# x in two leading transfers, and the attention bias laid out on the host, in a hybrid decoder layer

**Trace summary.** One profiled execution on the slowest core, in us unless ns is written; L12 is line 12 of the kernel. 1 busy time (PEld: TensorE's weight loads), 2 busy tenths in 40 slices (PEclk: granted clock), 3 DMA queues, 4 the chain that ended last, 5 costly groups with the idle time before them and its releaser, 6 DMA issues.

```text
span 234.3 us, 6229 instructions; the slowest of 8 cores (229.6 to 234.3 us)
## 1 busy us (share of the span) xinstructions
PE 194.1 (83%) x2635; PEld 182.1 (78%) x2635; DVE 165.3 (71%) x231; ACT 145.4 (62%) x218; POOL 86.0 (37%) x98
## 2 busy tenths in 40 slices
PE   4698489849996799559678879999999999989860
PEld 4377478859996799459577779999999999978850
DVE  2371996377985399754666699999999977675724
ACT  5332661596755596825635698888888675575510
POOL 7400430679997319856921000000000044132712
PEclk9679999967999999958999999999999999999995
DMA  6999989999997999999702979999999999998002
GB/s 148 262 289 349 258 169 224 317 330 338 273 92 157 318 269 336 331 345 334 270 14 88 337 186 287 271 326 325 338 327 324 341 337 278 306 355 259 5 3 95
DMA packets 19076, 59.81 MB, mean 255 GB/s; under 512 B 2297, under 2 KB 4481, under 8 KB 19048
## 3 DMA queue, kind: packets, MB, share of 16 engines
q1 hardware_dynamic: 18296, 58.33, 82.6%
q0 software_dynamic: 608, 1.05, 1.8%
q10 hardware_dynamic: 144, 0.03, 0.1%
HBM read 58.50 MB, written 0.91 MB: 253 GB/s over the span
## 4 chain that ended last, share of the span: by engine, by line
DVE 25%; DMA 25%; PE 19%; issue 9%; POOL 8%; ACT 6%; SPq 5%; DVEq 0%; ACTq 0%; POOLq 0%
DVE w_lo L612 18%; DMA ring<-in_weights 16%; DMA bias_by_distance<-by_dist 5%; PE ps L876 4%; PE ps L878 4%; PE ps L877 4%; DMA x<-in_x_t 4%; ACT w_hi L439 3%; POOL mix L381 2%; SPq L291 2%; POOL sq L393 2%; POOL total L389 2%; PE ps L885 2%; POOL mix_p L377 2%; DVE large L820 2%
## 5 line engine op out<-in xcount | busy, mean ns | idle before, releaser
L439 ACT ACTIVATE w_hi<-ring 128x1024 f16<-128x1024 f32 (+1 forms) x69 | 96.6, 1407 | 25.7 <-DMA ring<-in_weights 25.1
L876 PE MATMUL ps<-x_own,w_hi 128*128 128x136 f16 (+1 forms) x400 | 73.8, 225 | 10.7 <-issue 7.6
L612 DVE SCALAR_TENSOR_TENSOR w_lo<-ring,w_hi 128x2048 f16<-128x2048 f32 x29 | 66.2, 2287 | 10.7 <-ACT w_hi L439 10.7
L877 PE MATMUL ps<-x_own,w_hi 128*128 128x136 f16 (+1 forms) x400 | 73.5, 224 | 0.0
L878 PE MATMUL ps<-x_own,w_lo 128*128 128x136 f16 (+1 forms) x400 | 73.5, 224 | 0.0
L603 DVE SCALAR_TENSOR_TENSOR w_lo<-ring,w_hi 128x1024 f16<-128x1024 f32 x40 | 51.4, 1297 | 23.1 <-ACT w_hi L439 22.9
L876 PEld LDWEIGHTS ps<-x_own,w_hi 128*128 128x128 f16 x400 | 39.4, 99 | 14.0 <-issue 9.5
L876 PE MATMUL ps<-large,w_hi 128*128 128x136 f16 x256 | 45.8, 223 | 2.6 <-DVE w_lo L612 2.6
L877 PE MATMUL ps<-large,w_hi 128*128 128x136 f16 x256 | 45.8, 223 | 0.0
L878 PE MATMUL ps<-large,w_lo 128*128 128x136 f16 x256 | 45.8, 223 | 0.0
L877 PEld LDWEIGHTS ps<-x_own,w_hi 128*128 128x128 f16 x400 | 39.5, 99 | 0.1
(11 more groups left out here) (178 smaller groups left out, 332.1 us busy)
## 6 DMA issues: line engine op xcount, KB each, us to landing
ring<-in_weights SPq DMA_DIRECT2D x106, 512.0 KB, 13.2
x<-in_x_t SPq DMA_DIRECT2D x4, 264.0 KB, 5.5
large<-bias_by_distance SPq DMA_DIRECT2D x2, 512.0 KB, 11.2
out_y_t<-h SPq DMA_DIRECT2D x2, 272.0 KB, 2.4
inv_cnt<-in_inv_count POOLq DMA_DIRECT2D x1, 272.0 KB, 12.3
w_grp<-in_w_pool_grp POOLq DMA_DIRECT2D x1, 256.0 KB, 13.3
kx_t<-in_k_cache_t POOLq DMA_DIRECT2D x1, 64.0 KB, 9.9
v_cache<-in_v_cache POOLq DMA_DIRECT2D x1, 64.0 KB, 9.8
```

The lines of the kernel that those rows point to most:

```text
L439: act.activation(w_hi[:, i % PAIRS:i % PAIRS + count, :], ring[:, n % SLOTS:n % SLOTS + count, :], ACT.Copy, scale=W_SCALE).then_inc(hi_r, ...
L612: dve.scalar_tensor_tensor(out=w_lo[:, i:i + 2, :], in0=ring[:, q:q + 2, :], scalar=W_SCALE, in1=w_hi[:, i:i + 2, :], op0=ALU.mult, op1=AL ...
L876: pe.matmul(out, wh, ah, start=first, stop=False)
L877: pe.matmul(out, wh, al, start=False, stop=False)
```

**Old kernel.**

| of the page | |
|---|---|
| PE busy | 194.1 us, 83% |
| DVE busy | 165.3 us, 71% |
| ACT busy | 145.4 us, 62% |
| POOL busy | 86.0 us, 37% |
| DMA | 59.81 MB, mean 255 GB/s |
| `ring<-in_weights` x106 | 512 KB each, 13.2 us from issue to landing |
| `x<-in_x_t` x4 | 264 KB each, 5.5 us |
| `large<-bias_by_distance` x2 | 512 KB each, 11.2 us |
| ACT `w_hi`, idle before | 25.7 us, 25.1 of it ended by `ring<-in_weights` |

**Reference program.**

```python
u = rms_norm(x, g_pre) @ w_in + b_in                  # q, k, v, up, ga, gp
s = einsum(q, k) * HEAD_DIM ** -0.5 + bias            # bias = table[bucket(dist)], 256 keys per block
s = where(valid, s, NEG_INF)                          # 0 <= dist < 128, and no key before position 0
p = softmax over [s, sink];  o = p @ v
z = (mean of the last 2, 4, 8, 16 rows of up - up) @ w_grp * scale
m = sigmoid(ga) * (o @ w_attn_up) + sigmoid(gp) * (z @ w_pool_up)
h = x + rms_norm(m @ w_out, g_post_mix)
f = square(relu(rms_norm(h, g_pre_mlp) @ w_mlp_up)) @ w_mlp_down
y = h + rms_norm(f, g_post_mlp)
```

**Modification.** x comes in two transfers of four feature tiles instead of four of two; SyncE waits for the first of them before it issues weights, and GpSimd waits for the second before it issues the small inputs. The product of table and one-hot, its copies, the scratch tensor and the reads from it are gone; the bias is laid out on the host for each core and is read in one transfer after unit 5, the decoding sequence's in another. ScalarE takes the squares of a half of x before its scalings.

```diff
-            for i in range(4):
-                sp.dma_start(x[:, 2 * i:2 * i + 2, :], I["x_t"][:, 2 * i:2 * i + 2, :]).then_inc(x_in[i], 16)
+            for i in range(2):
+                four = slice(KD // 2 * i, KD // 2 * (i + 1))
+                sp.dma_start(x[:, four, :], I["x_t"][:, four, :]).then_inc(x_in[i], 16)
+            sp.wait_ge(x_in[0], 16)
             for n in range(N_UNITS):
...
-                if n == DIST_OUT_AFTER:
-                    sp.wait_ge(dist_r, 1)
-                    sp.dma_start(dist_dram, by_dist[:, :, :]).then_inc(dist_out, 16)
-                if n == BIAS_IN_AFTER:
-                    sp.wait_ge(dist_out, 16)
-                    for c in range(2):
-                        sp.dma_start(bias[:, :, c * WIN:(c + 1) * WIN], bass.AP(tensor=dist_dram.tensor, offset=c * (FY + WIN),
-                                     ap=[[1, P], [2 * FY, HEADS], [1, WIN]])).then_inc(bias_in, 16)
-                    sp.dma_start(bias_s[:, :], bass.AP(tensor=dist_dram.tensor, offset=FY + WIN - T_NEW,
-                                 ap=[[2 * FY, HEADS], [1, T_NEW], [1, KXW]])).then_inc(bias_s_in, 16)
+                if n == BIAS_AFTER:
+                    sp.dma_start(bias.rearrange("p h n -> p (h n)"), I["bias"]).then_inc(bias_in, 16)
+                    sp.dma_start(bias_s[:, :], I["bias_s"]).then_inc(bias_s_in, 16)
...
-            pool.dma_start(table[:, :], I["rel_bias_table"]).then_inc(tab_in, 16)
-            pool.dma_start(onehot[:, :], I["bucket_onehot"]).then_inc(tab_in, 16)
             pool.memset(eps[:, :], EPS).then_inc(const, 1)
-            pool.memset(by_dist[:, :, :], NEG).then_inc(const, 1)
...
+            pool.wait_ge(x_in[1], 16)
             pool.dma_start(sink[:, :], I["attn_sinks"].to_broadcast([P, HEADS])).then_inc(sink_in, 16)
...
-            for i in range(KD // 2):
-                act.wait_ge(x_in[i], 16)
-                act.activation(sq[:, 2 * i:2 * i + 2, :], x[:, 2 * i:2 * i + 2, :], ACT.Square).then_inc(sq_r, 1)
-                act.activation(gx[:, 2 * i + 1, :], x[:, 2 * i + 1, :], ACT.Copy, scale=column(V_GPRE + 2 * i + 1)).then_inc(gx_odd, 1)
+            for half in range(2):
+                act.wait_ge(x_in[half], 16)
+                both = range(KD // 4 * half, KD // 4 * (half + 1))
+                for i in both:
+                    act.activation(sq[:, 2 * i:2 * i + 2, :], x[:, 2 * i:2 * i + 2, :], ACT.Square).then_inc(sq_r, 1)
+                for i in both:
+                    act.activation(gx[:, 2 * i + 1, :], x[:, 2 * i + 1, :], ACT.Copy, scale=column(V_GPRE + 2 * i + 1)).then_inc(gx_odd, 1)
...
-            dve.wait_ge(dist_p, 1)
-            dve.wait_ge(const, 4)
-            dve.tensor_copy(by_dist[:, 1, WIN:2 * WIN], ps[0:HEADS, 4, 0:WIN])
-
-            dve.tensor_scalar(by_dist[:, 0, WIN:2 * WIN], ps[0:HEADS, 4, 0:WIN], column(V_PAST_NEG, HEADS), None, ALU.add)\
-                .then_inc(dist_r, 1)
...
-            pe.wait_ge(tab_in, 32)
-            pe.matmul(ps[0:HEADS, 4, 0:WIN], table[:, :], onehot[:, :], start=True, stop=True).then_inc(dist_p, 1)
...
+def bias_rows(table, dist, hidden_keys=0):
+
+    by_dist = np.concatenate([table[[bucket_of(d) for d in range(WIN)]], np.full((1, HEADS), NEG, np.float32)])
+    place = np.where((dist >= 0) & (dist < WIN), dist, WIN)
+    place[:, :hidden_keys] = WIN
+    return by_dist[place]
```

More of the change, by code:

```diff
@@ L60 @@
 C_OWN = C_BLK - PAST
-FY = 3 * P
 U_K, U_V, U_Q = 0, 1, 2
@@ L95 @@
 V_PS = V_GPOST2 + KD
-V_PAST_NEG = V_PS + PT_
-V_PAST = V_PAST_NEG + 1
+V_PAST = V_PS + PT_
 NVEC = V_PAST + 1
@@ L103 @@
 S_ALL = S_PS + PT_
-DIST_OUT_AFTER, BIAS_IN_AFTER = 5, 10
+BIAS_AFTER = 5
 ROT = 3
@@ L163, in build @@
         v_new = sb("v_new", [T_NEW, KVW])
-        table = sb("table", [BUCKETS, HEADS])
-        onehot = sb("onehot", [BUCKETS, WIN])
-        by_dist = sb("by_dist", [HEADS, 2, FY])
         large = sb("large", [P, 3, HEADS * 2 * WIN])
@@ L206, in build @@
         ps = ctx.enter_context(nc.psum_tensor("ps", [P, 8, 512], f32))
-        dist_dram = nc.dram_tensor("bias_by_distance", [HEADS, 2, FY], f32).ap()
-        x_in = [sem(f"x_in{i}") for i in range(4)]
+        x_in = [sem(f"x_in{i}") for i in range(2)]
         hi_r, lo_r, scaled_r = sem("weights_high"), sem("weights_low"), sem("columns_scaled")
@@ L217, in build @@
         w_in = [sem(f"w_in{i}") for i in range(SLOTS)]
-        vec_in, tab_in, sink_in, cnt_in, state_in, kc_in, vc_in, grp_in = (
-            sem(n) for n in ("vec_in", "table_in", "sink_in", "count_in", "state_in", "kcache_in", "vcache_in", "grp_in"))
-        dist_out, bias_in, bias_s_in = sem("dist_out"), sem("bias_in"), sem("bias_s_in")
+        vec_in, sink_in, cnt_in, state_in, kc_in, vc_in, grp_in = (
+            sem(n) for n in ("vec_in", "sink_in", "count_in", "state_in", "kcache_in", "vcache_in", "grp_in"))
+        bias_in, bias_s_in = sem("bias_in"), sem("bias_s_in")
         const, unit_done = sem("const"), sem("unit_done")
@@ L223, in build @@
         sq_r, sq_add, sums, rooted, rs_r, xn_r = (sem(n) for n in ("squares", "squares_added", "sums", "rooted", "rs_ready", "xn_ready"))
-        dist_p, dist_r, kv_r = sem("dist_product"), sem("dist_ready"), sem("kv_biased")
+        kv_r = sem("kv_biased")
         scored, shifted, dvs, exped, exped_s, normed, normed_s = (
@@ L305, in _ @@
             pool.memset(ones[:, :], 1.0).then_inc(const, 1)
-            pool.dma_start(table[:, :], I["rel_bias_table"]).then_inc(tab_in, 16)
-            pool.dma_start(onehot[:, :], I["bucket_onehot"]).then_inc(tab_in, 16)
             pool.memset(eps[:, :], EPS).then_inc(const, 1)
-            pool.memset(by_dist[:, :, :], NEG).then_inc(const, 1)
             pool.memset(ident[:, :], 0.0).then_inc(const, 1)
-            pool.wait_ge(const, 4)
+            pool.wait_ge(const, 3)
             pool.affine_select(out=ident[:, :], in_=ident[:, :], compare_op=ALU.not_equal, fill=1.0,
                                base=0, pattern=[[-1, P]], channel_multiplier=1).then_inc(const, 1)
+            pool.wait_ge(x_in[1], 16)
             pool.dma_start(sink[:, :], I["attn_sinks"].to_broadcast([P, HEADS])).then_inc(sink_in, 16)
@@ L625, in _ @@
             for i in range(KD // 2):
-                dve.wait_ge(x_in[i], 16)
+                dve.wait_ge(x_in[i // 2], 16)
                 dve.tensor_scalar(gx[:, 2 * i, :], x[:, 2 * i, :], column(V_GPRE + 2 * i), None, ALU.mult).then_inc(gx_even, 1)
@@ L691, in _ @@
             up_copy(0)
-            dve.wait_ge(bias_in, 32)
+            dve.wait_ge(bias_in, 16)
             dve.wait_ge(sink_in, 32)
@@ L942, in _ @@
                     waiting_unit(n, own_block, xo_lo, 2)
-            pe.wait_ge(const, 5)
+            pe.wait_ge(const, 4)
             pe.wait_ge(rooted, 1)
@@ L953, in _ @@
             pe.wait_ge(freed["D"], order[U_Q + QT - 1])
-            pe.wait_ge(dist_r, 1)
             pe.wait_ge(kv_r, 3)
@@ L1086, in _, with bucket_of @@
             branch_sums(2, SQ_LAST + KD)
-def bucket_onehot():
+def bucket_of(d):
     half = BUCKETS // 2
[L1092 to L1096, removed]
+    return d if d < half else min(BUCKETS - 1, half + int(math.log(d / half) / math.log(MAXD / half) * (BUCKETS - half)))
+def bias_rows(table, dist, hidden_keys=0):
[3 more added lines that the diff above has]
+    return by_dist[place]
 def inv_count(core):
@@ L1110, in vector_columns @@
     by_feature = np.concatenate(parts).reshape(-1, P).T
-    place = np.array([[NEG, 0.0] if core == 0 else [0.0, 1.0]], np.float32)
+    place = np.array([[0.0 if core == 0 else 1.0]], np.float32)
     return np.ascontiguousarray(np.concatenate([by_feature, np.repeat(place, P, axis=0)], axis=1))
@@ L1152 @@
         "weights": weight_units(x), "attn_sinks": x["attn_sinks"], "sink_rows": np.repeat(x["attn_sinks"][0], T_NEW).reshape(-1, 1),
-        "rel_bias_table": x["rel_bias_table"], "bucket_onehot": bucket_onehot(), "w_pool_grp": x["w_pool_grp"],
+        "w_pool_grp": x["w_pool_grp"],
     }
+    table = x["rel_bias_table"]
+    dist = (P - 1 - np.arange(P))[:, None] + WIN - np.arange(2 * WIN)[None]
+    dist_s = (T_NEW - 1 - np.arange(T_NEW))[:, None] + WIN - np.arange(KXW)[None]
+    shared["bias_s"] = np.ascontiguousarray(bias_rows(table, dist_s).transpose(2, 0, 1).reshape(HEADS * T_NEW, KXW))
     padded = np.concatenate([np.zeros((P, D), np.float32), x["x_prompt"][0]])
@@ L1159 @@
         in_maps.append(dict(
-            shared, x_t=feature_tiles(rows), vectors=vector_columns(x, c), inv_count=inv_count(c),
+            shared, x_t=feature_tiles(rows),
+            bias=np.ascontiguousarray(bias_rows(table, dist, 0 if c else WIN).transpose(0, 2, 1).reshape(P, HEADS * 2 * WIN)), vectors=vector_columns(x, c), inv_count=inv_count(c),
             k_cache_t=np.ascontiguousarray(x["cache_k_win"][0, c].reshape(WIN, KVW).T),
```

**Effect.** Run time went up by 0.84%.

The changed kernel takes 241.88 us (median of 27 runs, 238.01 to 247.32), the kernel before 239.29 us (26 runs, 236.35 to 244.24). The ratio is 1.0084, with a 95% interval of 1.0046 to 1.0122: slower by about 2 us, clear of noise but under 2%, where 6.5 us less were forecast. The profiled execution took 240.64 us.

A forecast was written before the change was run, and what follows sets the result against it. Transfers were taken to set the pace of the first 50 us; x, earlier weights and vanished waits start GpSimd's chain 6 to 8 us earlier, about 1 us given back: 6.5 us off 239.7, 233.2 us, range 228.5 to 238.0.

The forecast's parts named there:

- transfer time lost from 24 to 36 us: Bias read back in small pieces at 249 and 152 GB/s, against 345 before: 5 us of transfer time lost.
- x alone in front: At the start, x ahead of other transfers frees about 3 us before the reciprocal and the first weight products.
- Weight units 3 to 4 us earlier: After x alone in front, weight units were to land some 3 to 4 us earlier.
- The waits go: VectorE's 2 us bias wait at 37.96 us goes, and most of ScalarE's 2.46 us for a weight unit at 44.63 us.
- GpSimd's chain: Scaling and pooling from 48.24 us run without a gap and hold the gate stage's end; start 6 to 8 us earlier.
- The other side: Weights start about 2 us later, 1 MB bias delays units from 6 on some 3 us, 2 us wait saved: 243 us.

The follow-up runs named there:

- the bias part alone: Kernel before with the bias laid out on the host and read in one transfer after unit 5, x and weight start as before: ratio 1.0086.
- The front alone: Kernel before with x in two transfers, weights held behind the first half, small inputs behind the second, bias path as before: ratio 1.0042.

**Why the prediction was wrong.**

The measured time, 241.9 us, lies beyond the forecast range of 228.5 to 238.0 us, and on the other side of no change.

- **The step that failed: transfer time lost from 24 to 36 us was counted as time won.** The prediction read 5 us of lost transfer time from the low rates there (249 and 152 GB/s) and let them bring the weights behind the bias earlier. In the kernel before the bias was issued behind unit 10 (a unit is 512 KB of weights), so the units that set the pace up to the scores (3 to 9) were ahead of it. Behind the slow stretch, up to 50 us, ScalarE waited for one unit only, 0.9 to 2.5 us for unit 13 on six of eight cores. The new place, behind unit 5, puts 1 MB ahead of units 6 to 9. ScalarE copied unit 6 5.2 us later in the mean over cores (27.3 to 32.5 us) and unit 9 5.4 us later (31.9 to 37.3); 3.2 us came back behind it, 1.2 of them the wait for the bias, and the first addition to the scores came 2.2 us later (38.4 to 40.6). **This place of the bias is the main cause of the outcome:** the bias part alone, on the old front, took 1.0086 of the time before (1.0033 to 1.0139); with the bias issued behind unit 10 it was 1.0041, and with its issue also held until unit 5 had landed 1.0017 (0.9984 to 1.0049; the first and the last interval still overlap a little). The step from unit 5's copy to unit 6's went with it: 4.7 us with the bias between them and 1.5 us in the other two. The mean core of the bias part alone took 230.9 us, and 229.5 us with the bias late and held, on the same chip: 1.5 us for the moment of one transfer, or 2.7 us if each is held against the kernel before beside it (229.6 and 230.9 us). In the full change, moving the bias behind unit 9 brought unit 9 3.8 us forward (37.3 to 33.5) and the total to about 1.004 to 1.005, from few runs. The Trainium skill ("DMA: Bandwidth & Descriptors", queues, rings and completion order) says that each DMA engine takes the descriptors of a ring in order; the step of 5 us behind the bias agrees.
- **One run does not fit that account.** With SyncE's wait for x taken away, unit 9 was copied at 33.9 us, 3.4 us earlier than in the changed kernel, and the kernel took 1.0144 (1.0082 to 1.0205) of the time before. What it lost after the first stage stays open.
- **A cost that the prediction did not have: partners drift apart.** Time is that of the slowest core, and the prediction reasoned on one core. With the bias part on the old front the two cores of a pair (0/1, 2/3, 4/5, 6/7) end 6.0 to 6.5 us apart, 2.8 to 3.5 us before. With the bias late and held this turned a mean core 1.4 us faster into a slowest core 0.6 us slower (234.3 to 233.7). It begins early: from 12 to 15 us one partner moved 324 to 342 GB/s and the other 115 to 169. It is not the form of the bias transfer: with the read-back alone replaced by the wide one, partners stayed 2.7 us apart and the kernel was 0.5% faster (0.9954). Nor is it the waits of SyncE: with them put back the split from 12 to 15 us was the same (322 to 344 and 139 to 190 GB/s). What is left is the rest of the bias part: the product of table and one-hot with its copies, and the two small table loads that stood ahead of GpSimd's other loads, which without them start 2 us earlier. None was tried by itself, and the cause stays open. In the full change, where GpSimd's loads wait for x, partners are 4.5 us apart, and from 12 to 15 us the pairs moved 228 and 305, 279 and 356, 242 and 332, 280 and 259 GB/s. The Trainium skill ("HBM Reference", specifications) says that the two cores of a domain share its bandwidth and that each gets about 358 GB/s when both stream; with the bias late and held the even share is not kept in that stretch (340 and 158 GB/s).
- **x alone in front was to give 3 us.** The total shows nothing of them. The first square root came 1.4 us earlier in the mean, but on the profile's slowest core at 14.9 us, later than anywhere before (12.5 to 14.4). SyncE issued the first weight at 4.7 to 9.4 us, depending on the core, and not at 2.6 us, and GpSimd its first input behind x at 6.6 to 11.0 us and not at 4.1 us. From 15 to 20 us, when these inputs and the weights travelled together, a core moved 227 GB/s in the mean, and 312 before; what part the inputs have in that was not tried. The front alone took 1.0042 (0.9995 to 1.0088).
- **Weight units 3 to 4 us earlier:** true of unit 3 alone (3.7 us in the mean), and worth nothing, since unit 6 was late.
- **The waits go:** right. In the kernel before VectorE waited 1.4 to 2.8 us for the bias on five cores, and ScalarE for unit 13; in the changed kernel no core does either. Over the eight cores these waits were 1.2 and 1.0 us in the mean, half of the 2 and 2.46 us that core 7 showed and the sum used.
- **GpSimd's chain, from the second half of the probabilities on, was to start 6 to 8 us earlier:** VectorE inverted that half's sums at 48.1 us in the mean and not at 47.0. What GpSimd's chain started from was the first half: its sums were inverted 2.9 us later (43.4 to 46.3), the scalings of both halves then ran without a gap, and the pooling branch ended 3.8 us later (74.5 to 78.3). That the chain carries its start to the end was right, with the other sign.
- **The other side was worked out and set aside.** The prediction's counter-case gave 243 us: weights starting 2 us late, 3 us for 1 MB ahead of unit 6, 2 us of bias wait saved. The time was 241.9 us. Its middle term holds: the bias between units 5 and 6 cost 3.2 us (1.5 to 4.7). The weights started 3.7 us late in the mean (6.3 and 2.6 us) and the wait saved was 1.2 us, so that the sum came so near is in part luck. The range, however, stopped at 238.0, below that case; 243 us is 1.4% more and belongs to the class within 2%, which had 0.35, and the chance of a gain over 2% was set at 0.58. The profile held the evidence: in the kernel before, ScalarE waited for a weight unit ahead of every copy from unit 3 to unit 9 (0.2 to 5.1 us on core 7), so a transfer put ahead of them was bound to be waited for.

**What to carry to other kernels.**

A stretch of low transfer rate costs nothing if what it delays has slack; before counting it as a gain, list which transfers the engines wait for and what the change puts ahead of them in the queue. A large transfer belongs behind the units that pace the stage and just early enough for its own use; here its moment alone moved the mean core by 1.5 to 2.7 us. Where cores share memory, look at the spans of all of them: a change can make the mean core faster and the slowest one slower, and only the slowest is timed.

**What the runs showed of the hardware.**

- Partner cores do not always share evenly at the start: 340 and 158 GB/s from 12 to 15 us on cores 1 and 0, with the bias part alone, issued behind unit 10 and held until unit 5 had landed, although their programs are the same. Which partner is ahead changes from pair to pair and from run to run.
- x, two transfers of 528 KB in front of everything, is slow on some cores of the changed kernel: on core 2 the first half was there 9.4 us after the start and the second near 11 us, at 132 GB/s from 0 to 6 us and 65 GB/s from 6 to 12 us. On core 3 the first half was there at 4.7 us.
- GpSimd's eight scalings of the probabilities, the same work on every core, took 12.0 to 13.1 us from the first to the last in the changed kernel and 11.5 to 13.4 us in the kernel before, where on four cores a wait of 0.15 to 1.5 us stood between the halves. What makes them differ was not isolated.
